# Selection stage of a two-block transformer kernel: VectorE's steps of the top-k search dealt out over a unit's products

## The chip, the cores and the metric

The kernel runs on one NeuronCore of a Trainium2 chip. The metric is the device time of one execution in microseconds (us). TensorE (PE in the profile), VectorE (DVE), ScalarE (ACT), GpSimd (POOL) and SyncE (SP) each work through a list of instructions of their own, in order, and wait for one another at semaphores that are written by hand.

## The reference, cut to what matters

A short-convolution layer and a stick-breaking attention layer come first, and then a block with a sparse attention; only that sparse attention is touched. For each query, an indexer scores every earlier key, the 256 highest scores are kept, and softmax attention runs over those keys alone:

```python
logits = jnp.einsum('bqhd,bsd->bqhs', qib, kf_idx) * (IDX_DIM ** -0.5)      # 8 index heads of 64
score = jnp.einsum('bqhs,bqh->bqs', jax.nn.relu(logits), wb) * (N_IDX_HEADS ** -0.5)
score = jnp.where(causal[None], score, -jnp.inf)
_, sel = lax.top_k(score, k_top)                                             # k_top = 256
s = jnp.einsum('bqhgd,bqkhd->bqhgk', qg, k_sel) * (HEAD_DIM ** -0.5)         # 8 heads
p = jax.nn.softmax(s, axis=-1)
o = jnp.einsum('bqhgk,bqkhd->bqhgd', p, v_sel)
```

There are 2048 queries in 16 blocks of 128 (`Q_BLOCK`).

## The kernel before, in words

**The stage.** `phase_select_attend` (about 2250 to 2910 us of the span) goes through the 16 blocks in the order 0, 1, 4, 6, 8, 10, 12, 14, 15, 13, 11, 9, 7, 5, 3, 2; "block n" is from here on the n-th in this order. Blocks 0 to 15 have 128, 256, 640, 896, 1152, 1408, 1664, 1920, 2048, 1792, 1536, 1280, 1024, 768, 512 and 384 keys. A block has four slots, one for each pair of heads (`pair` 0 to 3), and a slot has one unit for each group of 512 keys: one unit in blocks 0, 1, 14 and 15, two in 2, 3, 12 and 13, three in 4, 5, 10 and 11, four in 6 to 9. Every engine's program is a loop over the units `u`.

**The products.** `share(u)` lists the products of PE in a unit, of two kinds: `attend` products (scores of a head of a later slot, 1.6 slots ahead) and `index` products (indexer scores of the block three ahead). They go to five PSUM banks `pr` in turn: a product can start when the one five before it has been taken out of its bank. DVE takes out an `attend` product with `mask` (L3254: adds the bias that hides unselected keys and takes the row's minimum); ACT takes out an `index` product with `rectify` (L3111), into one of three `relu` buffers, which DVE adds to the block's `score` (L3232, L3235, `add_score`) before it is free.

**What follows a mask.** Of the masks of one head the last one counts here: behind it ACT does `raise_e` (L3102, the exponential), and in the next unit `leave` (L3119), which empties the PSUM buffers `turn`. PE's unit is: two `turn_over` (L3521, transposes, which want `raise_e` and a free `turn` buffer), the products (L3499, L3500), and `weigh` (L3535) for the unit before, which in a block's first unit wants ACT's `leave_outputs` (L3125). ACT's unit is: `leave` twice, `rectify`, `raise_e`, and then its steps of the search.

**The search.** The 256 best scores of a row are found by counting how many lie over a guessed level, four counts on ACT (`count_signs`, L3159 to L3165; its last one in pair 2) and two or four on DVE (`count_at`, L3277 to L3282), two blocks ahead (`soon`). One block ahead (`now`) DVE ends it: `find_edge` (L3293, L3297, waits for `lacking` of POOL), `drop_above` (L3305), twice `best_eight` (L3314, L3317) and `mark_eight` (L3322), `check_selection` (L3379: reads a flag that POOL writes), `set_bias` (L3329). `in_quarter` says in which unit a step stands: `find_edge` at the start of pair 0, the first `best_eight` at its first quarter, the first `mark_eight` at its third; the second ones at 0 and 2 quarters of pair 1, check and bias at its third; the counts in pair 3. `divide` (L3396) multiplies the finished outputs by `spread`, which a DMA of SP brings in the first unit of pair 1. In DVE's loop all these stand behind the unit's last product: first `divide`, then the steps.

Of the kernel before, what the change touches and what calls it, by code (L numbers as in the profile page):

```python
# [2623 lines left out]
def phase_select_attend(nc, sem, p_t, rot_hi, rot_lo, bit_int, bit_val, half_powers, rank_row, inverse_t, mix_t, ident, space, w_out):  # L2624
# [15 lines left out]
    ON_ACT = COUNTS // 2  # L2640
# [31 lines left out]
    def groups_of(s):  # L2672
        return parts(s // PAIRS)
# [7 lines left out]
    steered = [b for b in selecting if b - 2 in blocks and keys(b - 2) >= LONG]  # L2681
# [62 lines left out]
    def share(u):  # L2744

        if u < 0:
            return [p for at, p in timed if at < 0]
        s, g = units[u]
        steps = len(groups_of(s))
        return [p for at, p in timed if at >= 0 and int(at) == s and int((at - s) * steps) == g]  # L2750
# [13 lines left out]
    def in_quarter(u, pair, quarter):  # L2764

        s, g = units[u]
        return s % PAIRS == pair and quarter * len(groups_of(s)) // 4 == g

    def first_step(u, pair):
        return units[u][0] % PAIRS == pair and units[u][1] == 0  # L2770

    def block_of(u):
        return units[u][0] // PAIRS

    def to_select(u, ahead):
        b = block_of(u) + ahead
        return b if b in selecting else None
# [23 lines left out]
    with ExitStack() as ctx:  # L2801
# [423 lines left out]
        def _(dve):  # L3225
            def add_score(qb, h, m):
                at, n = sums(qb)[m]
                a = adds[qb, h, m]
                dve.wait_ge(relu_done, relus[qb, h, min(2 * m + 1, len(parts(qb)) - 1)] + 1)
                w, s = w_idx[:, ORDER[qb], h:h + 1], score[:, qb % AHEAD, at:at + n]  # L3230
                if h == 0:
                    ins = nc.vector.tensor_scalar(s, relu[:, a % R_DEEP, 0:n], w, None, ALU.mult)  # L3232
                else:
                    dve.wait_ge(scored, a + 1 - len(sums(qb)))
                    ins = nc.vector.scalar_tensor_tensor(s, relu[:, a % R_DEEP, 0:n], w, s, ALU.mult, ALU.add)  # L3235
                ins.then_inc(scored, 1)
# [161 lines left out]
            def split_weights(k):  # L3398
                dve.wait_ge(space.out_w_hi_done, k + 1)
                nc.vector.tensor_tensor(space.out_w_lo[k][:], space.out_w_raw[k][:], space.out_w_hi[k][:].bitcast(F32), ALU.subtract).then_inc(space.out_w_lo_done, 1)  # L3400

            dve.wait_ge(wi_left, 1)

            waiting = []
            for u in range(-1, U):
                if u >= 0:
                    while waiting:
                        add_score(*waiting.pop(0))
                    if first_step(u, 3):
                        invert(block_of(u))  # L3410
                for kind, qb, h, m in share(u):
                    if kind == "attend":
                        mask(qb, h, m)
                    elif m % 2 or m == len(parts(qb)) - 1:
                        waiting.append((qb, h, m // 2))
                        if len(waiting) == R_DEEP:
                            add_score(*waiting.pop(0))
                if u < 0:
                    continue
                qb, now, soon = block_of(u), to_select(u, 1), to_select(u, 2)  # L3420
                if first_step(u, 1) and 0 < qb < LAST:
                    divide(qb - 1)
                if in_quarter(u, 0, 0) and now:
                    find_edge(now)
                    drop_above(now)
                if in_quarter(u, 0, 1) and now:
                    best_eight(now, 0)
                if in_quarter(u, 0, 3) and now:
                    mark_eight(now, 0)
                if in_quarter(u, 1, 0) and now:  # L3430
                    best_eight(now, 1)
                if in_quarter(u, 1, 2) and now:
                    mark_eight(now, 1)
                if in_quarter(u, 1, 3) and now:
                    dve.wait_ge(bits_in, 64)
                    check_selection(now)
                    set_bias(now)
                for k, (pair, quarter) in enumerate(((1, 3), (2, 2 if three_steps(soon) else 1))):
                    if in_quarter(u, pair, quarter) and soon in steered:
                        flatten(soon, 1 + k)  # L3440
                for k, (pair, quarter) in enumerate(((3, 0), (3, 2)) if soon in steered else ((3, 0), (3, 1), (3, 2), (3, 3))):
                    if in_quarter(u, pair, quarter) and soon:
                        count_at(soon, ON_ACT + k)
                if units[u][1] == 0:
                    for k in weights_at.get(divmod(units[u][0], PAIRS), ()):
                        split_weights(k)
                for t in range(2):
                    if first_step(u, t) and qb == LAST:
                        dve.wait_ge(space.out_m_in[t], 48)
                        nc.vector.tensor_tensor(space.out_m[:, t], space.out_m[:, t], space.out_g[:, t], ALU.mult).then_inc(space.out_gated, 1)  # L3450
# [361 lines left out]
```

## Time and profile before

| | us |
|---|---|
| three runs, median | 3098.11 |
| three runs, lowest and highest | 3097.19, 3100.33 |
| the profiled execution | 3096.28 |
| its span (first to last instruction) | 3094.4 |
| DVE busy in the span | 2241.3 (72%), 3273 instructions |
| ACT busy | 1629.2 (53%) |
| PE busy | 2959.2 (96%), granted clock 0.982 of full speed on average |

Times in the rows below are counted from the start of the span. "Idle before" is time in which the engine had nothing running, put down to the instruction that released it.

### The profile page before, as it was taken

How to read it: one execution, taken by the hardware profiler on the slowest of the kernel's cores; microseconds unless marked ns; L12 is line 12 of the kernel's file. 1: busy time of each engine (PE TensorE's matmuls, PEld its weight loads, DVE VectorE, ACT ScalarE, POOL GpSimd, SP SyncE). 2: the span in 40 equal slices, each digit the busy share in tenths (PEclk: the TensorE clock that was granted, in tenths of full speed). 3: DMA queues.
4: the chain of work that ended last, by engine and by line, in shares of the span. 5: the costliest groups of instructions: out<-in, count | busy, mean ns of one | idle time of the engine just before them, and what ended most of it. 6: DMA issues, size and time to landing. Idle time of an engine off the chain costs nothing. (4 is left out here: it accounts for less than half of the span.)

```text
span 3094.4 us, 48393 instructions
## 1 busy us (share of the span) xinstructions
PE 2959.2 (96%) x17512; PEld 2371.5 (77%) x17512; DVE 2241.3 (72%) x3273; ACT 1629.2 (53%) x2919; POOL 286.5 (9%) x673
## 2 busy tenths in 40 slices
PE   6999999999999999999999999999977899999899
PEld 5888888888878886777777788888756677777687
DVE  8888977766576757898879765534368998888553
ACT  5344422232454546777768533221278898888510
POOL 0000000000000001111100000000012333233100
PEclk8999999999999999999999999999989999999999
DMA  4434422257764423111116344232561111111774
GB/s 123 124 106 118 153 79 68 68 183 246 217 171 140 174 100 113 33 29 56 46 56 225 99 136 136 89 128 80 131 137 45 25 32 29 25 39 39 165 225 138
DMA packets 375234, 334.66 MB, mean 108 GB/s; under 512 B 97274, under 2 KB 328186, under 8 KB 368972
## 3 DMA queue, kind: packets, MB, share of 16 engines
q1 hardware_dynamic: 368676, 294.73, 33.2%
q0 software_dynamic: 5600, 36.51, 3.4%
q8 instruction: 143, 2.34, 0.3%
q14 instruction: 95, 0.78, 0.1%
q10 hardware_dynamic: 720, 0.31, 0.0%
HBM read 212.84 MB, written 108.68 MB: 104 GB/s over the span
## 5 line engine op out<-in xcount | busy, mean ns | idle before, releaser
L678 PE MATMUL p_oa_acc<-s_h_a_hi,s_mx_w_hi 128*128 128x512 f32 x744 | 291.8, 392 | 10.9 <-DVE s_h_a_lo L420 9.4
L325 ACT ACTIVATE s_mx_w_hi<-s_mx_raw 128x512 fp32r<-128x512 f32 x224 | 138.5, 628 | 310.0 <-PE p_oa_acc L678 237.6
L678 PE MATMUL p_oa_acc<-s_h_a_lo,s_mx_w_hi 128*128 128x512 f32 x744 | 290.6, 391 | 0.0
L678 PE MATMUL p_oa_acc<-s_h_a_hi,s_mx_w_lo 128*128 128x512 f32 x744 | 290.6, 391 | 0.0
L1784 DVE TENSOR_TENSOR_SCAN s_st_prod<-s_st_soft,s_st_prod 128x512 f32<-128x512 f32 x192 | 234.6, 1268 | 15.1 <-ACT s_st_soft L1710 15.1
L1710 ACT ACTIVATE s_st_soft<-p_st_z 128x512 f32<-128x512 f32 (+3 forms) x320 | 153.5, 534 | 111.2 <-PE p_st_z L1837 110.7
L3521 PE MATMUL p_sa_turn<-s_ident,s_sa_arg 128*128 128x128 f32 x1088 | 165.8, 289 | 41.0 <-ACT s_sa_prob L3119 22.5
L462 DVE TENSOR_TENSOR s_mx_w_lo<-s_mx_raw,s_mx_w_hi 128x512 fp32r<-128x512 f32 x224 | 153.0, 683 | 53.9 <-ACT s_mx_w_hi L325 52.5
L2610 PE MATMUL p_pr_ps<-s_h_hi,s_pr_w_hi 128*128 128x512 f32 (+1 forms) x680 | 183.1, 390 | 0.9 <-DVE s_pr_w_lo L2466 0.6
L2610 PE MATMUL p_pr_ps<-s_h_hi,s_pr_w_lo 128*128 128x512 f32 (+1 forms) x680 | 182.9, 389 | 0.0
L2610 PE MATMUL p_pr_ps<-s_h_lo,s_pr_w_hi 128*128 128x512 f32 (+1 forms) x680 | 182.9, 389 | 0.0
L3521 PEld LDWEIGHTS p_sa_turn<-s_ident,s_sa_arg 128*128 128x128 f32 x1088 | 120.9, 145 | 78.1 <-issue 52.3
L3102 ACT ACTIVATE s_sa_arg<-s_sa_arg,s_sa_low_top 128x128 f32<-128x128 f32 (+15 forms) x128 | 155.1, 1213 | 47.7 <-DVE s_sa_low_top L3254 47.2
L678 PEld LDWEIGHTS p_oa_acc<-s_h_a_hi,s_mx_w_hi 128*128 128x128 f32 x744 | 140.3, 189 | 41.2 <-issue 12.3
L3111 ACT ACTIVATE s_sa_relu<-p_sa_pr 128x512 f32<-128x512 f32 (+3 forms) x304 | 154.3, 562 | 23.4 <-DVE s_sa_score L3235 12.3
L3235 DVE SCALAR_TENSOR_TENSOR s_sa_score<-s_sa_relu,s_sa_w_idx,s_sa_score 128x1024 f32<-128x1024 f32 (+7 forms) x154 | 153.7, 1021 | 12.5 <-ACT s_sa_relu L3111 11.5
L678 PEld LDWEIGHTS p_oa_acc<-s_h_a_hi,s_mx_w_lo 128*128 128x128 f32 x744 | 140.4, 189 | 29.2
L678 PEld LDWEIGHTS p_oa_acc<-s_h_a_lo,s_mx_w_hi 128*128 128x128 f32 x744 | 140.4, 189 | 29.0
L3535 PE MATMUL p_sa_o_sum<-s_sa_prob,s_sa_v_nat 128*64 128x128 f32 x2176 | 158.8, 286 | 3.6 <-ACT s_sa_o L3125 3.6
L3535 PEld LDWEIGHTS p_sa_o_sum<-s_sa_prob,s_sa_v_nat 128*64 128x64 f32 x2176 | 119.4, 140 | 54.6 <-issue 46.1
L1855 PE MATMUL p_st_turn<-s_ident,s_st_prod 128*128 128x128 f32 x1088 | 157.2, 282 | 3.2 <-DVE s_st_prod L1784 3.1
L3119 ACT ACTIVATE s_sa_prob<-p_sa_turn 128x512 f32<-128x512 f32 (+3 forms) x320 | 153.4, 536 | 10.7 <-PE p_sa_turn L3521 10.1
(457 smaller groups left out, 7360.1 us busy)
## 6 DMA issues: line engine op xcount, KB each, us to landing
s_mx_raw<-in_w_in_a SPq DMA_DIRECT2D x128, 256.0 KB, 3.9
s_pb_ada<-in_w_ada SPq DMA_DIRECT2D x16, 768.0 KB, 6.9
s_pr_raw<-in_w_in SPq DMA_DIRECT2D x21, 512.0 KB, 6.2
s_pr_work<-s_pr_stage SPq DMA_DIRECT2D x38, 256.0 KB, 4.4
d_rot_hi<-s_pr_rot POOLq DMA_DIRECT2D x9, 1024.0 KB, 4.2
d_rot_lo<-s_pr_stage POOLq DMA_DIRECT2D x9, 1024.0 KB, 6.3
d_y_t<-s_mx_y SPq DMA_DIRECT2D x16, 512.0 KB, 5.6
s_oa_y_raw<-d_y_t SPq DMA_DIRECT2D x16, 512.0 KB, 7.4
```

The lines of the kernel that those rows point to most:

```text
L462: nc.vector.tensor_tensor(w_lo[:, m], raw[g % 2][:, m], w_hi[:, m].bitcast(F32), ALU.subtract).then_inc(lo_done, 1)
L678: ins = nc.tensor.matmul(bank, w[:, m, k, :], a[:, m, k, :], start=(k == 0 and n == 0), stop=(k == KH - 1 and n == 2))
L1710: nc.scalar.activation(soft[:, u % DEEP, s, 0:n], z[u % 2 * 2 + s][:, 0:n], ACT.Sigmoid, scale=-SCALE).then_inc(softened, 1)
L1784: nc.vector.tensor_tensor_scan(prod[:, b, s, 0:n][:, ::-1], back, back, carry, ALU.mult, ALU.bypass).then_inc(multiplied, 1)
L1855: ins = nc.tensor.transpose(turn[i % 2][:, c:c + P], prod[:, u % DEEP, s, c:c + P], ident[:])
L2610: ins = nc.tensor.matmul(ps[b % 2][0:cols, t * 512:(t + 1) * 512], w[b % 2][:, k, 0:cols], a[:, k, t * 512:(t + 1) * 512], start=(k == 0 a ...
L3102: nc.scalar.activation(row, row, ACT.Exp, scale=-1.0, bias=low_top[:, s % DEEP, side, len(parts(qb)) - 1:len(parts(qb))], accum_out=total[ ...
L3111: nc.scalar.activation(relu[:, a % R_DEEP, half:half + n], pr[p % BANKS][:, 0:n], ACT.Relu).then_inc(relu_done, 1)
L3119: nc.scalar.activation(prob[:, u % P_DEEP, side, 0:w], turn[turn_of["prob", u, side] % 2][:, 0:w], ACT.Copy).then_inc(p_ready, 1)
L3235: ins = nc.vector.scalar_tensor_tensor(s, relu[:, a % R_DEEP, 0:n], w, s, ALU.mult, ALU.add)
L3521: ins = nc.tensor.transpose(turn[i % 2][:, c:c + P], arg[:, s % DEEP, side, at + c:at + c + P], ident[:])
L3535: ins = nc.tensor.matmul(o_ps[side * HD:side * HD + HD, pair * P:pair * P + P], v_nat[:, (at + c) // P, kv * HD:kv * HD + HD], prob[:, u % ...
```

## The change

`behind_product` turns the quarter of a step into a number of products of its unit, and a new function `select(u, n, of)` emits the steps that are due behind the n-th of `of` products. It is called behind each product in DVE's loop, so that steps stand between the masks and additions of a unit, where they all stood behind them. The steps, their operands, their semaphores and their order among themselves are the same, and so are the other engines' programs. `divide` and `flatten` stay at the end of the unit, and so stand behind the steps now.

```diff
+    def behind_product(u, quarter, of):
+
+        s, g = units[u]
+        groups = len(groups_of(s))
+        return -(-of * min(4, (quarter + 1) * groups - 4 * g) // 4)
...
+            def select(u, n, of):
+
+                def due(pair, quarter):
+                    return in_quarter(u, pair, quarter) and behind_product(u, quarter, of) == n
+
+                now, soon = to_select(u, 1), to_select(u, 2)
+                if due(0, 0) and now:
+                    find_edge(now)
+                    drop_above(now)
+                if due(0, 1) and now:
+                    best_eight(now, 0)
+                if due(0, 3) and now:
+                    mark_eight(now, 0)
+                if due(1, 0) and now:
+                    best_eight(now, 1)
+                if due(1, 2) and now:
+                    mark_eight(now, 1)
+                if due(1, 3) and now:
+                    dve.wait_ge(bits_in, 64)
+                    check_selection(now)
+                    set_bias(now)
+                for k, (pair, quarter) in enumerate(((3, 0), (3, 2)) if soon in steered else ((3, 0), (3, 1), (3, 2), (3, 3))):
+                    if due(pair, quarter) and soon:
+                        count_at(soon, ON_ACT + k)
...
-                for kind, qb, h, m in share(u):
+                made = share(u)
+                for n, (kind, qb, h, m) in enumerate(made):
                     if kind == "attend":
                         mask(qb, h, m)
                     elif m % 2 or m == len(parts(qb)) - 1:
                         waiting.append((qb, h, m // 2))
                         if len(waiting) == R_DEEP:
                             add_score(*waiting.pop(0))
+                    if u >= 0:
+                        select(u, n + 1, len(made))
                 if u < 0:
                     continue
+                if not made:
+                    select(u, 0, 0)
...
                 if first_step(u, 1) and 0 < qb < LAST:
                     divide(qb - 1)
-                if in_quarter(u, 0, 0) and now:
-                    find_edge(now)
...
```

In a slot of four units every quarter ends a unit, so that blocks 6 to 9 only see `divide` and the second `best_eight` change places, and blocks 10 and 11 too; in blocks 4 and 5 `find_edge` and `drop_above`, the second `best_eight` and one count go ahead of the unit's last mask.

On DVE, the second half of the unit of block 1, pair 1, before. `s_sa_arg` rows are `mask`, `s_sa_score` rows `add_score`, MAX and `s_sa_listed` are `best_eight`, MATCH_REPLACE is `mark_eight`, `s_sa_o` is `divide`, TENSOR_LOAD the check:

```order
L3254 ISA s_sa_arg,s_sa_low_top<-p_sa_pr2,s_sa_bias 128x256
L3254 ISA s_sa_low_top 128x1
L3254 ISA s_sa_arg,s_sa_low_top<-p_sa_pr1,s_sa_bias 128x256
L3254 ISA s_sa_low_top 128x1
L3235 SCALAR_TENSOR_TENSOR s_sa_score<-s_sa_relu,s_sa_w_idx,s_sa_score 128x1024
L3235 SCALAR_TENSOR_TENSOR s_sa_score<-s_sa_relu,s_sa_w_idx,s_sa_score 128x128
L3396 TENSOR_TENSOR s_sa_o<-s_sa_o,s_sa_spread 128x512
L3314 MAX s_sa_best<-s_sa_place 128x8
L3317 SCALAR_TENSOR_TENSOR s_sa_listed<-s_sa_beyond,s_sa_best 128x8
L3322 MATCH_REPLACE s_sa_place<-s_sa_listed,s_sa_place 128x656
L3379 TENSOR_LOAD s_sa_reported
```

And with the change (its lines stand six further down):

```order
L3260 ISA s_sa_arg,s_sa_low_top<-p_sa_pr2,s_sa_bias 128x256
L3260 ISA s_sa_low_top 128x1
L3320 MAX s_sa_best<-s_sa_place 128x8
L3323 SCALAR_TENSOR_TENSOR s_sa_listed<-s_sa_beyond,s_sa_best 128x8
L3260 ISA s_sa_arg,s_sa_low_top<-p_sa_pr1,s_sa_bias 128x256
L3260 ISA s_sa_low_top 128x1
L3328 MATCH_REPLACE s_sa_place<-s_sa_listed,s_sa_place 128x656
L3241 SCALAR_TENSOR_TENSOR s_sa_score<-s_sa_relu,s_sa_w_idx,s_sa_score 128x1024
L3241 SCALAR_TENSOR_TENSOR s_sa_score<-s_sa_relu,s_sa_w_idx,s_sa_score 128x128
L3385 TENSOR_LOAD s_sa_reported
```

The search of eight stands between the two masks, `mark_eight` ahead of the additions, and `divide` has left for a place behind the bias.

On DVE, the first unit of block 12, pair 3, with the counts for block 14 (`s_sa_count`, `s_sa_go_d`, `s_sa_guess`), before:

```order
L3254 ISA s_sa_arg,s_sa_low_top<-p_sa_pr2,s_sa_bias 128x512
L3254 ISA s_sa_low_top 128x1
L3254 ISA s_sa_arg,s_sa_low_top<-p_sa_pr4,s_sa_bias,s_sa_low_top 128x256
L3254 ISA s_sa_low_top 128x1
L3277 TENSOR_SCALAR s_sa_junk_d,s_sa_count<-s_sa_score,s_sa_guess 128x512
L3280 TENSOR_SCALAR s_sa_go_d<-s_sa_count,s_sa_width 128x1
L3282 TENSOR_SCALAR s_sa_guess<-s_sa_go_d,s_sa_width,s_sa_guess 128x1
```

With the change:

```order
L3260 ISA s_sa_arg,s_sa_low_top<-p_sa_pr2,s_sa_bias 128x512
L3260 ISA s_sa_low_top 128x1
L3283 TENSOR_SCALAR s_sa_junk_d,s_sa_count<-s_sa_score,s_sa_guess 128x512
L3286 TENSOR_SCALAR s_sa_go_d<-s_sa_count,s_sa_width 128x1
L3288 TENSOR_SCALAR s_sa_guess<-s_sa_go_d,s_sa_width,s_sa_guess 128x1
L3260 ISA s_sa_arg,s_sa_low_top<-p_sa_pr4,s_sa_bias,s_sa_low_top 128x256
L3260 ISA s_sa_low_top 128x1
```

A whole count now stands ahead of the head's last mask.

On DVE, the unit of block 14, pair 1, before:

```order
L3254 ISA s_sa_arg,s_sa_low_top<-p_sa_pr3,s_sa_bias 128x512
L3254 ISA s_sa_low_top 128x1
L3254 ISA s_sa_arg,s_sa_low_top<-p_sa_pr4,s_sa_bias 128x512
L3254 ISA s_sa_low_top 128x1
L3396 TENSOR_TENSOR s_sa_o<-s_sa_o,s_sa_spread 128x512
L3314 MAX s_sa_best<-s_sa_place 128x8
L3317 SCALAR_TENSOR_TENSOR s_sa_listed<-s_sa_beyond,s_sa_best 128x8
L3322 MATCH_REPLACE s_sa_place<-s_sa_listed,s_sa_place 128x400
L3379 TENSOR_LOAD s_sa_reported
```

With the change, from the unit's second search of eight to the first mask of pair 2:

```order
L3320 MAX s_sa_best<-s_sa_place 128x8
L3323 SCALAR_TENSOR_TENSOR s_sa_listed<-s_sa_beyond,s_sa_best 128x8
L3260 ISA s_sa_arg,s_sa_low_top<-p_sa_pr4,s_sa_bias 128x512
L3260 ISA s_sa_low_top 128x1
L3328 MATCH_REPLACE s_sa_place<-s_sa_listed,s_sa_place 128x400
L3385 TENSOR_LOAD s_sa_reported
...
L3335 TENSOR_SCALAR s_sa_bias<-s_sa_place 128x384
L3402 TENSOR_TENSOR s_sa_o<-s_sa_o,s_sa_spread 128x512
L3260 ISA s_sa_arg,s_sa_low_top<-p_sa_pr0,s_sa_bias 128x512
```

`divide`, which waits for a DMA, stood ahead of the search's last steps and now stands behind the bias.

## Rows read from the trace of the kernel before

**Rows 1.** Windows: stretch, length, then busy PE, PEld, DVE, ACT, POOL, PEclk, DMA.

```profile
2300.00:2400.00 100.00, 76.31 (x479) 59.42 (x477) 84.29 (x182) 86.88 (x195) 23.46 (x48) 0.91 0.23 51
2600.00:2700.00 100.00, 96.94 (x828) 76.63 (x827) 88.07 (x179) 88.61 (x148) 29.37 (x77) 1.00 0.14 31
```

**Rows 2.** Waits from 2270 to 2870 us: total, times, longest.

```profile
PE p_sa_turn L3521 <- ACT s_sa_prob L3119: 20.7, 35, 1.9
PE p_sa_pr L3499 <- DVE s_sa_low_top L3254: 20.0, 11, 4.1
...
DVE s_sa_arg L3254 <- PE p_sa_pr L3500: 41.3, 55, 1.8
...
ACT s_sa_arg L3102 <- DVE s_sa_low_top L3254: 36.7, 36, 2.1
```

**Rows 3.** Timeline of block 1, pair 1: start, duration, instruction, idle before.

```profile
2296.92 0.42 DVE L3254 CUSTOM_DVE_ANT_0 s_sa_arg<-p_sa_pr,s_sa_bias 128x256 f32<-128x256 f32 x1 [1.37 <-PE p_sa_pr L3500]
...
2300.47 0.83 DVE L3322 MATCH_REPLACE8 s_sa_place<-s_sa_listed,s_sa_place 128x656 f32<-128x656 f32 x1
...
2298.64 0.28 ACT L3111 ACTIVATE s_sa_relu<-p_sa_pr 128x128 f32<-128x128 f32 x1 [0.78 <-DVE s_sa_score L3235]
...
2304.66 0.50 PE L3499 MATMUL p_sa_pr<-s_sa_ki_qi_q 128*128 128x512 f32 x1 [2.91 <-ACT s_sa_relu L3111]
```

**Rows 4.** Timeline of block 2, pair 3, ACT's last count and DVE's first.

```profile
2352.54 0.39 ACT L3165 ACTIVATE s_sa_guess<-s_sa_go_a,s_sa_guess,s_sa_width 128x1 f32<-128x1 f32 x1
...
2352.21 0.62 DVE L3254 CUSTOM_DVE_ANT_0 s_sa_arg<-p_sa_pr,s_sa_bias,s_sa_low_top 128x384 f32<-128x384 f32 x1
2352.96 1.41 DVE L3277 TENSOR_SCALAR_CACHE_REDUCE s_sa_junk_d<-s_sa_score,s_sa_guess 128x1152 bf16<-128x1152 f32 x1
```

**Rows 5.** Timeline of block 3, pair 0, DVE's drop behind the last mask.

```profile
2366.74 1.42 DVE L3305 SCALAR_TENSOR_TENSOR s_sa_place<-s_sa_score,s_sa_edge 128x1152 f32<-128x1152 f32 x1
```

**Rows 6.** Timeline of block 3, pair 3, with the counts for block 5.

```profile
2398.09 0.39 ACT L3165 ACTIVATE s_sa_guess<-s_sa_go_a,s_sa_guess,s_sa_width 128x1 f32<-128x1 f32 x1
...
2401.10 0.69 DVE L3254 CUSTOM_DVE_ANT_0 s_sa_arg<-p_sa_pr,s_sa_bias 128x512 f32<-128x512 f32 x1 [1.71 <-PE p_sa_pr L3500]
...
2410.32 0.69 DVE L3254 CUSTOM_DVE_ANT_0 s_sa_arg<-p_sa_pr,s_sa_bias 128x512 f32<-128x512 f32 x1 [0.92 <-PE p_sa_pr L3500]
```

**Rows 7.** Timeline of block 4, pair 0, ACT's exponential and DVE's drop.

```profile
2418.10 1.26 ACT L3102 ACTIVATE s_sa_arg<-s_sa_arg,s_sa_low_top 128x1152 f32<-128x1152 f32 x1 [1.31 <-DVE s_sa_low_top L3254]
...
2418.20 1.68 DVE L3305 SCALAR_TENSOR_TENSOR s_sa_place<-s_sa_score,s_sa_edge 128x1408 f32<-128x1408 f32 x1
```

**Rows 8.** Timeline from block 12, pair 3, to block 13, pair 1.

```profile
2847.14 0.75 DVE L3277 TENSOR_SCALAR_CACHE_REDUCE s_sa_junk_d<-s_sa_score,s_sa_guess 128x512 bf16<-128x512 f32 x1 [0.19 <-POOL s_sa_guess L3008]
...
2848.49 0.75 DVE L3277 TENSOR_SCALAR_CACHE_REDUCE s_sa_junk_d<-s_sa_score,s_sa_guess 128x512 bf16<-128x512 f32 x1
...
2862.82 0.69 DVE L3314 MAX8 s_sa_best<-s_sa_place 128x8 f32<-128x512 f32 x1
...
2851.61 0.94 ACT L3102 ACTIVATE s_sa_arg<-s_sa_arg,s_sa_low_top 128x768 f32<-128x768 f32 x1 [1.77 <-DVE s_sa_low_top L3254]
...
2856.97 1.09 PE L3535 MATMUL p_sa_o_sum<-s_sa_prob,s_sa_v_nat 128*64 128x128 f32 x16 [2.10 <-ACT s_sa_o L3125]
...
2865.12 1.06 PE L3521 MATMUL p_sa_turn<-s_ident,s_sa_arg 128*128 128x128 f32 x8 [0.88 <-ACT s_sa_prob L3119]
```

**Rows 9.** Timeline of block 14, pairs 0 to 3.

```profile
2878.13 0.68 DVE L3254 CUSTOM_DVE_ANT_0 s_sa_arg<-p_sa_pr,s_sa_bias 128x512 f32<-128x512 f32 x1
...
2878.93 0.28 POOL L2972 TENSOR_SCALAR s_sa_over<-s_sa_lack 128x8 f32<-128x8 f32 x1
...
2885.64 0.69 DVE L3396 TENSOR_TENSOR s_sa_o<-s_sa_o,s_sa_spread 128x512 f32<-128x512 f32 x1 [2.77 <-DMA s_sa_spread<-d_inverse_t]
...
2889.88 0.72 ACT L3102 ACTIVATE s_sa_arg<-s_sa_arg,s_sa_low_top 128x512 f32<-128x512 f32 x1 [5.11 <-DVE s_sa_low_top L3254]
...
2890.75 1.11 PE L3521 MATMUL p_sa_turn<-s_ident,s_sa_arg 128*128 128x128 f32 x4 [4.50 <-ACT s_sa_arg L3102]
```

More of the change, by code:

```diff
@@ L3417, in _ @@
                             add_score(*waiting.pop(0))
+                    if u >= 0:
+                        select(u, n + 1, len(made))
                 if u < 0:
                     continue
-                qb, now, soon = block_of(u), to_select(u, 1), to_select(u, 2)
+                if not made:
+                    select(u, 0, 0)
+                qb, soon = block_of(u), to_select(u, 2)
                 if first_step(u, 1) and 0 < qb < LAST:
                     divide(qb - 1)
-                if in_quarter(u, 0, 0) and now:
-                    find_edge(now)
[L3425 to L3437, printed above, removed]
                 for k, (pair, quarter) in enumerate(((1, 3), (2, 2 if three_steps(soon) else 1))):
@@ L3440, in _ @@
                         flatten(soon, 1 + k)
-                for k, (pair, quarter) in enumerate(((3, 0), (3, 2)) if soon in steered else ((3, 0), (3, 1), (3, 2), (3, 3))):
-                    if in_quarter(u, pair, quarter) and soon:
-                        count_at(soon, ON_ACT + k)
                 if units[u][1] == 0:
```

## The prediction, made before the changed kernel ran

> **What bounds the kernel now.** I read the windows first, then the waits, then the timeline of the units in which an instruction of VectorE changes its place. The windows [rows 1] split the stage in two. In its middle (2600 to 2700, blocks of four units) PE is busy 96.94 of 100 us: PE sets the time there, and what DVE does matters only where it stops PE. At the stage's start (2300 to 2400, blocks 1 to 3) PE is busy 76.31 of 100, DVE 84.29 and ACT 86.88: none is full, and the time is set by the chain that goes round them: PE's product, DVE's mask, ACT's exponential, PE's transposes, ACT's emptying of `turn`. The end of the stage (blocks 12 to 15) is built like the start. A delay or gain there lasts: the engines' programs are in order, all feed PE in the end, and the middle has too few PE waits (3.06 of 100 us) to take much up.
>
> The waits [rows 2] show where the chain is tight. PE waits 20.7 us in 35 places for ACT's `leave` (`turn`), and 20.0 us in 11 places, up to 4.1 at once, for DVE's masks. ACT waits 36.7 us in 36 places for the last mask. Against that, DVE waits 41.3 us in 55 places for a product of PE before a mask. So the change trades two things. A step of the search that stands ahead of a unit's last mask holds back that mask, and with it ACT's 36.7 us kind of wait. The same step can fill one of DVE's 41.3 us of waits, where what it needs is there already. DVE's work for a unit is the same sum in both orders, so that nothing is won where DVE doesn't wait.
>
> **The change part by part.** Work removed and added: none. Only DVE's order changes; no other engine's list does. SP's loads behind `divide` (the next `spread`) go out later by the steps now ahead of it, with slots between them and their use, so this costs nothing; if that cover were gone, `divide` would wait longer, which is the resource of rows 9 and not elsewhere seen to be late. In blocks 6 to 11 only `divide` and MAX change places, behind all masks of the unit. The most that this can hold back is the 0.69 us of a `divide` or a MAX [rows 8, 9], on a step whose reader is a block away. I take 0, and up to 0.7 once or twice in the range.
>
> Block 1, pair 1 [rows 3]. The mask at 2296.92 waited 1.37 for its product, and MAX can now stand there. But `mark_eight` (0.83) goes ahead of the two additions, and ACT's `rectify` at 2298.64 already waited 0.78 for an addition that frees its `relu` buffer; PE then waits 2.91 at 2304.66 for ACT. I take +0.9: the 0.83 with its small load of values, which the order lists as part of the step. Bounds: 0, if the MAX moved into the 1.37 gives it back, and +1.5, if MAX (0.69 at its nearest row [rows 8]) adds to it.
>
> Block 2, pair 3 [rows 4]. ACT's last count ends at 2352.54 + 0.39 = 2352.93, and DVE's first count starts at 2352.96, so this count waits for ACT. A mask that stood ahead of it used that time; it now stands behind. That mask has two thirds of the 512-key mask's work or more, 0.69 [rows 6]: I take +0.6. Bounds 0 and +2.0 (a mask behind the count of 1.41 too). In block 0, pair 3, the counts wait for ACT's last one in either order: 0.
>
> Block 3, pair 0 [rows 5]. `find_edge` and `drop_above` (1.42, and some 0.2 for the find) go ahead of the last mask, and ACT's exponential hangs on that mask: +1.6. Lower bound 0, if PE's `weigh` covers it.
>
> Block 3, pair 3 [rows 6]. The gain: ACT's last count is ready at 2398.09 + 0.39 = 2398.48, and DVE's mask at 2401.10 waited 1.71 and the one at 2410.32 waited 0.92 for products. A count of that length (near the 1.68 of the drop in [rows 7]) fills the first and would more than fill the second. I take −1.7 and −0.9, and −0.3 for a smaller wait of the same kind: −2.9 in all. But those waits are for PE, which may come no earlier: upper bound 0, since filling a wait brings the mask forward only if DVE is the one that is behind afterwards.
>
> Block 4, pair 0 [rows 7]. ACT waited 1.31 for the mask at 2418.10 and the 1.68 of `drop_above` with its find now stand ahead of it: 1.68 + 0.2 = +1.9. Bounds 0, and +3.6 with the same thing in block 5, whose count and drop are as long; I take block 5 at 0, because the rows are denser on PE towards the middle.
>
> Block 12, pair 3, to block 13, pair 1 [rows 8]. One whole count, 2848.49 − 2847.14 = 1.35, now stands ahead of the last mask, for which ACT waits 1.77 at 2851.61, and for ACT PE waits 2.10 at 2856.97. In block 13, pair 1, it is MAX and `listed` (0.69 and nearly 0.2), ahead of the mask behind which PE waits 0.88 at 2865.12. 1.35 + 0.87 = +2.2. Bounds 0 and +2.9.
>
> Block 14 [rows 9]. `divide` waited 2.77 for its DMA (of `spread`) with the rest of the search queued behind it; behind that queue ACT waited 5.11 and PE 4.50. Now the second MAX, `mark_eight`, the check and the bias go first, in the DMA's time: −2.77. `divide` still stands ahead of pair 2's first mask, so the DMA's arrival (2885.64) stays a bound for it. I give back 0.9: find and drop now stand ahead of pair 0's second mask, and the find wants POOL's `lacking`, ready at 2878.93 + 0.28 = 2879.21, when the first mask ended at 2878.13 + 0.68 = 2878.81: 0.4; the other 0.5 is for MAX ahead of a mask for which ACT is waiting. So −1.9. Bounds −2.8 and 0.
>
> The sum: 0.9 + 0.6 + 1.6 − 2.9 + 1.9 + 2.2 − 1.9 = +2.4. Against the profiled execution (3096.28, of which 1.9 lie outside the span) this gives 3098.7. That execution lies 1.83 under the median of the runs, 3098.11, and the prediction is made for the median: **3100.5**.
>
> **A rule of the skill that speaks for a gain.** The trace says that DVE has 84.29 and 88.07 us of work in 100 [rows 1], and that PE waits for it in 11 places [rows 2]. The Trainium skill, "Perfetto Trace Analysis", section "Optimizing Scalar/DVE Operations", says that where Scalar or Vector "aren't saturated, but are causing bubbles on other engines", splitting instructions up may let work be done sooner. Its first condition is half met here, and by it the sum would be that of the first rival below.
>
> **The rivals.** *Waits filled* (faster, chance 0.15). The four waits of DVE that I can name, 1.37 + 1.71 + 0.92 [rows 3, 6] and 2.77 [rows 9], are filled, and the last masks have slack enough for what stands ahead of them: −6.8, so 3091.3. For it: DVE's 41.3 us of such waits, six times as much. Against it: each wait is for a product of PE, which doesn't come earlier by itself, and ACT's 36.7 us say that last masks have no slack.
>
> *Last masks late everywhere* (slower, 0.28). The gains of block 3 don't come (2.9 of them), for the mask behind a filled wait ends no sooner, and block 5 costs as much as block 4 (1.7), block 1 its 0.6 more and block 2 1.4 more. The sum is 2.4 + 2.9 + 1.7 + 0.6 + 1.4 = +9.0, so 3107; with block 14's gain lost too (1.9), 3109. For it: the wait on `low_top` is the largest of ACT's, and PE waits for ACT in 35 places. It decides from about +6.2 on, when half of that has come.
>
> *Absorbed* (same, part of the forecast's band). The steps moved are in the shadow of other waits: PE's waits for `turn` end where they did, the whole is within 1 us of 0, 3098. That the change does next to nothing in the blocks of the middle, by far the longest part, is sure from the order; this rival says the same of its ends.
>
> **How the numbers follow.** A measurement of this kernel can tell about 0.2%, 6.2 us, from no change: "same" is 3091.9 to 3104.3. The forecast with its bounds near and the absorbed rival lie inside: 0.57, of which the forecast itself 0.35 and the absorbed rival 0.22. Slower by more: 0.28, faster by more: 0.15. The range for 8 in 10 leaves out about one tenth on each side: 3093 below (past −5, most of the first rival and a little less), 3110 above (all terms at their dear ends but the last). The two cases in the band alone would give 3096 to 3103.
>
> **What the profile of the changed kernel would show.** Right: ACT's waits for `low_top` (36.7) grow, above all in blocks 3, 4 and 12, by 1 to 2 us at the places named, DVE's waits for products (41.3) shrink by 3 or more, PE's 4.50 at block 14's pair 2 falls to about 2.6, with `divide` behind the bias; and 2600 to 2700 keeps about 97 us of PE. Block 3, pair 3 would show masks without a wait ahead of them. Wrong: if PE's waits at the places of rows 3, 5, 7 and 8 haven't grown, the last masks had slack and the time is that of the first rival. If block 3 is no faster though DVE's waits are gone, the gain was PE's to give. A new long wait of DVE ahead of a mask, for ACT's counts, POOL or a DMA, with PE idle behind it, would be the second rival at one place, dearer than I have it.

## The result and the profile after

| | us |
|---|---|
| before, median (9 runs) | 3096.17 |
| changed, median (9 runs) | 3107.66 |
| lowest and highest, changed | 3102.65, 3110.22 |
| ratio, 95% interval | 1.0033 [1.0024, 1.0042] |
| profiled execution of the changed kernel | 3110.20, span 3108.4 |

The kernel is slower: by 11.5 us at these medians, by 0.33% in the ratio. The forecast had 3100.5, +2.4 on its starting value.

**Windows** of the kernel after, columns as in [rows 1]:

```profile
2300.00:2400.00 100.00, 79.92 (x475) 61.86 (x475) 81.20 (x176) 84.50 (x194) 22.29 (x48) 0.84 0.23 51
2600.00:2700.00 100.00, 96.72 (x822) 76.29 (x821) 88.41 (x171) 89.23 (x147) 30.89 (x84) 1.00 0.14 31
```

The middle is what it was. At the start PE shows more busy time (79.92 against 76.31) for about as many matmuls (475 against 479), because its granted clock was 0.84 in this stretch and not 0.91: busy time grew without work.

**Waits** from 2270 to 2870 us, the same four as in [rows 2]:

```profile
PE p_sa_turn L3539 <- ACT s_sa_prob L3125: 20.9, 34, 3.4
PE p_sa_pr L3517 <- DVE s_sa_low_top L3260: 10.9, 8, 2.8
...
DVE s_sa_arg L3260 <- PE p_sa_pr L3518: 49.4, 61, 3.1
...
ACT s_sa_arg L3108 <- DVE s_sa_low_top L3260: 43.8, 38, 3.1
```

Three of these speak to the change. ACT's wait for last masks grew from 36.7 to 43.8. PE's wait for masks fell from 20.0 to 10.9, its longest from 4.1 to 2.8. DVE's wait for products did not shrink but grew, from 41.3 to 49.4: a step that fills one wait makes another elsewhere.

**A ruler.** ACT's exponential (L3102, L3108 after) runs 128 times in both kernels, twice for each pair. I take the start of a pair's second one, counted from the first of all, and subtract the kernel before. The rows of ACT's timeline for block 4, pair 1, in the kernel after:

```profile
2419.88 1.26 ACT L3108 ACTIVATE s_sa_arg<-s_sa_arg,s_sa_low_top 128x1152 f32<-128x1152 f32 x1 [2.50 <-DVE s_sa_low_top L3260]
```

In the kernel before it is 2418.10 [rows 7], and the first ones start at 2258.5 and 2258.4: 2419.88 − 2258.51 − (2418.10 − 2258.41) = +1.7. Done for all, with blocks and pairs named by the head that the exponential belongs to. Its mask stands in an earlier slot of DVE's loop: the exponentials of block 2, pair 0, and of block 4, pair 0, show DVE's units of block 1, pair 3, and of block 3, pair 3.

| exponential | after, against before |
|---|---|
| block 1, pair 0 | 0.0 |
| block 2, pair 0 | +4.9 |
| block 2, pair 2 | +1.2 |
| block 4, pair 0 | +4.0 |
| block 4, pair 1 | +1.7 |
| block 5, pair 2 | +7.3 |
| block 6, pair 0 to block 12, pair 0 | +7.1 to +7.0 |
| block 14, pair 1 | +8.3 |
| block 15, pair 0 | +4.8 |
| block 15, pair 3 (the last) | +9.8 |
| end of the span | +13.9 |

So blocks 6 to 11 carry the shift through unchanged. The start of the stage costs 7, blocks 12 and 13 cost 1.3, block 14 gives back 3.5, block 15 takes 5 more, and 4 more are lost after the last exponential, which no rival had. The profiled execution lies 2.5 over the median of its kernel, and this table is one trace against one: not all of each entry is the change's, as shown further down.

### The profile page after: what moved, and what is told of

It is laid out like the page before. It is cut to its first block and busy times, and to the rows that moved or that the text cites. A ratio compares the mean times of both kernels' runs of the same rounds, so it can differ in the third digit from the quotient of the medians.

```text
span 3108.4 us, 48393 instructions
## 1 busy us (share of the span) xinstructions
PE 2966.4 (95%) x17512; PEld 2375.9 (76%) x17512; DVE 2238.2 (72%) x3273; ACT 1629.0 (52%) x2919; POOL 280.1 (9%) x673
## 5 line engine op out<-in xcount | busy, mean ns | idle before, releaser
L678 PE MATMUL p_oa_acc<-s_h_a_hi,s_mx_w_hi 128*128 128x512 f32 x744 | 291.1, 391 | 11.8 <-DVE s_h_a_lo L420 9.4
L3108 ACT ACTIVATE s_sa_arg<-s_sa_arg,s_sa_low_top 128x128 f32<-128x128 f32 (+15 forms) x128 | 155.0, 1212 | 61.5 <-DVE s_sa_low_top L3260 58.3
L1855 PEld LDWEIGHTS p_st_turn<-s_ident,s_st_prod 128*128 128x128 f32 x1088 | 116.2, 141 | 54.8 <-issue 48.3
```

The costliest lines, as they stand in the source:

```text
L678: ins = nc.tensor.matmul(bank, w[:, m, k, :], a[:, m, k, :], start=(k == 0 and n == 0), stop=(k == KH - 1 and n == 2))
L1855: ins = nc.tensor.transpose(turn[i % 2][:, c:c + P], prod[:, u % DEEP, s, c:c + P], ident[:])
L3108: nc.scalar.activation(row, row, ACT.Exp, scale=-1.0, bias=low_top[:, s % DEEP, side, len(parts(qb)) - 1:len(parts(qb))], accum_out=total[ ...
```

## The experiments

All kernels have one addition to the changed code, a function `dealt` that says for a step whether it stands among the products (new) or behind `divide` at the unit's end (as before):

```diff
-                    return in_quarter(u, pair, quarter) and behind_product(u, quarter, of) == n
+                    if not in_quarter(u, pair, quarter):
+                        return False
+                    if dealt(u, pair, quarter):
+                        return behind_product(u, quarter, of) == n
+                    return n is None
...
                     divide(qb - 1)
+                select(u, None, 0)
```

"Over before" is the difference to the median of the kernel before on the same chip, in the same rounds.

### Three parts that make up the whole

First all of it but block 14 (`return b < 14`), expected:

> The change, except that in block 14 all steps of the search and divide stand as before. Theory A (last masks held back in blocks 1 to 5 and 12 to 13 cost some 8 us, and what block 14 gains is taken back by its transfers): the exponentials run 7 us late in the middle and 8.3 late at block 14, and the time is 8 to 10 us over before, near that of the full change. Theory B (the swap in block 14 costs by itself, since the last loads land later): the time is 6 to 8 over before and clearly, by 3 or more, under the full change (11.5 over before).

Measured: 3102.48 against 3095.60, +6.9, ratio 1.0023 [1.0015, 1.0032].

Block 14 alone (`return b == 14`), expected:

> The kernel before, with the new order in block 14 alone. Theory A: the exponentials of block 14's end and block 15 start come 3.5 us earlier, but the gate's product of block 15 waits for its DMA as much longer, so the time is within 1.5 us of before. Theory B: 3 to 5 us over before. My prediction's own step (the gain lasts): 1.9 under before.

Measured: 3099.18, +3.6, ratio 1.0011 [1.0002, 1.0020]. Between them the two parts hold: 6.9 + 3.6 = 10.5 of about 11. Theory B was right about size, and my prediction's −1.9 for block 14 has the wrong sign.

The counts alone (`return pair == 3`):

> The kernel before, with only the counts (pair 3 of a block) dealt out. If counts ahead of the last mask carry the loss: 4 or more over before. If they fill waits, as the prediction had it for block 3: 2 to 3 under before there, against 0.6 and 1.35 lost in blocks 2 and 12, in all within 1 of before. By the exponentials of the changed kernel (up 1.81 at block 3's pair 3, down 2.36 after it) I expect +1.

Measured: 3091.42, −4.2, ratio 0.9983 [0.9974, 0.9992]. None of the expectations had it: this is a gain, larger than I gave it.

All other steps of blocks 0 to 13 (`return pair < 3 and b < 14`):

> The kernel before, with only find, drop, the searches of eight, their marks, check and bias of blocks 0 to 13 dealt out. Theory A: this carries most of the loss, 5 to 8 over before, above all in blocks 4 and 5, where the exponentials of the changed kernel fell back by 5 us. If it is 3 or less, the counts or the two together carry it.

Measured: 3107.99, +12.4, ratio 1.0039 [1.0027, 1.0051], well over the 5 to 8 expected. The three parts give −4.2 + 12.4 + 3.6 = +11.8, the whole +11.5.

The exponentials of the counts' run fall 3.6 at block 2, pair 1, and 3.9 at block 4, pair 1, and rise by 2.6 and 0.2 one place earlier: −1.0 for the counts of block 1, pair 3, and −3.6 for those of block 3, pair 3. The latter in the counts' run (timeline, PE's row, then DVE's):

```profile
2405.54 0.50 PE L3526 MATMUL p_sa_pr<-s_sa_k_hi,s_sa_ki_qi_q 128*128 128x512 f32 x1 [1.87 <-DVE s_sa_low_top L3260]
...
2399.96 0.69 DVE L3260 CUSTOM_DVE_ANT_0 s_sa_arg<-p_sa_pr,s_sa_bias 128x512 f32<-128x512 f32 x1
...
2400.57 1.68 DVE L3283 TENSOR_SCALAR_CACHE_REDUCE s_sa_junk_d<-s_sa_score,s_sa_guess 128x1408 bf16<-128x1408 f32 x1
...
2402.73 2.08 DVE L3241 SCALAR_TENSOR_TENSOR s_sa_score<-s_sa_relu,s_sa_w_idx,s_sa_score 128x1024 f32<-128x1024 f32 x2
2404.72 0.75 DVE L3260 CUSTOM_DVE_ANT_0 s_sa_arg<-p_sa_pr,s_sa_bias,s_sa_low_top 128x512 f32<-128x512 f32 x1
...
2407.82 0.69 DVE L3260 CUSTOM_DVE_ANT_0 s_sa_arg<-p_sa_pr,s_sa_bias 128x512 f32<-128x512 f32 x1
```

In the kernel before, the same stretch was (PE's row, then DVE's):

```profile
2408.95 0.80 PE L3499 MATMUL p_sa_pr<-s_sa_k_hi,s_sa_ki_qi_q 128*128 128x512 f32 x1 [4.14 <-DVE s_sa_low_top L3254]
...
2401.72 1.68 DVE L3277 TENSOR_SCALAR_CACHE_REDUCE s_sa_junk_d<-s_sa_score,s_sa_guess 128x1408 bf16<-128x1408 f32 x1
...
2403.99 1.68 DVE L3277 TENSOR_SCALAR_CACHE_REDUCE s_sa_junk_d<-s_sa_score,s_sa_guess 128x1408 bf16<-128x1408 f32 x1
...
2406.16 2.07 DVE L3235 SCALAR_TENSOR_TENSOR s_sa_score<-s_sa_relu,s_sa_w_idx,s_sa_score 128x1024 f32<-128x1024 f32 x2
2408.14 0.74 DVE L3254 CUSTOM_DVE_ANT_0 s_sa_arg<-p_sa_pr,s_sa_bias,s_sa_low_top 128x512 f32<-128x512 f32 x1
```

Both counts of the unit and two additions stood in a row between the masks at 2401.10 and 2408.14, and PE, with all its banks full, waited 4.14 for the second. Dealt out, one count stands ahead of the mask at 2399.96 and one behind it, and PE's wait is 1.87. DVE's own waits are gone too: in the kernel before the masks at 2399.03, 2401.10 and 2410.32 waited 0.34, 1.71 and 0.92 for their products ([rows 6] has the last two), and in the counts' run no mask of this stretch waits. From the instruction behind the additions ahead of it (2397.69 before, 2396.54 now) to the mask at 2416.81 before and 2412.03 now, DVE does the same work in 15.5 us instead of 19.1. That is the 3.6: DVE set the pace there, and the time that it had stood idle was won.

In block 1, pair 3, the first count stands ahead of the last mask and waits 2.27 for ACT's last count; the exponential behind that mask is the one that rises by 2.6. Behind it PE's wait of 3.01 for a mask at 2324.29 in the kernel before is gone, and the balance is the −1.0. Two more of PE's waits for masks fell, from 3.42 to 1.72 (at 2289.60 before) and from 3.98 to 2.59 (at 2365.80), but the exponentials there end up only 0.2 earlier: a shorter wait of PE alone was no gain.

### Which step costs, and how much of itself

No step ahead of its unit's last mask, block 14 as before:

```diff
+        last_mask = max([n + 1 for n, p in enumerate(share(u)) if p[0] == "attend"], default=0)
+        return max(last_mask, -(-of * min(4, (quarter + 1) * groups - 4 * g) // 4))
...
+                return pair < 3 and b < 14
```

> As the run with find, drop, eights, marks and bias of blocks 0 to 13 dealt out (12 over before), but no step ahead of its unit's last mask: only in block 1 do some stand ahead of the unit's trailing additions, and divide stands behind the steps in all blocks. Theory (steps ahead of a last mask cost, and divide's place is free): within 1.5 of before. Rival (divide's place, or a step ahead of additions, costs): 3 or more over before; the exponentials would show it in block 1 or evenly over the blocks.

Measured: 3102.76, +7.9, ratio 1.0027 [1.0017, 1.0036]. The rival was right, and it needed a second run to say which half. `divide` behind the steps in blocks 1 to 13, all else as before:

```diff
-                if first_step(u, 1) and 0 < qb < LAST:
+                if qb == 14 and first_step(u, 1):
                     divide(qb - 1)
                 select(u, None, 0)
+                if first_step(u, 1) and 0 < qb < 14:
+                    divide(qb - 1)
```

> The kernel before, with divide behind the search's steps in the units of blocks 1 to 13, and nothing else. The prediction took this for nothing. If that holds: within 1.5 of before, and the 7.9 that the run without steps ahead of last masks lost belong to block 1, whose steps stood ahead of the additions there. Rival (divide's place costs, through SP's loads queued behind it): 4 or more over before.

Measured: 3094.06, −1.0, ratio 1.0000 [0.9991, 1.0009]. `divide`'s place is free. What remains of the other kernel's edit is block 1, where steps stood behind the masks but ahead of the additions. Its timeline there, ACT's row, PE's row, and DVE's between:

```profile
2303.56 0.28 ACT L3118 ACTIVATE s_sa_relu<-p_sa_pr 128x128 f32<-128x128 f32 x1 [2.65 <-DVE s_sa_score L3242]
...
2304.38 0.44 PE L3549 MATMUL p_sa_turn<-s_ident,s_sa_arg 128*128 128x128 f32 x2 [2.97 <-ACT s_sa_arg L3109]
...
2300.32 0.82 DVE L3321 MAX8 s_sa_best<-s_sa_place 128x8 f32<-128x640 f32 x1
...
2301.45 0.82 DVE L3329 MATCH_REPLACE8 s_sa_place<-s_sa_listed,s_sa_place 128x656 f32<-128x656 f32 x1
2302.20 1.54 DVE L3242 SCALAR_TENSOR_TENSOR s_sa_score<-s_sa_relu,s_sa_w_idx,s_sa_score 128x1024 f32<-128x1024 f32 x2
```

`rectify` waits 2.65 for an addition, against 0.78 in [rows 3]; ACT's exponential is queued behind `rectify`, and PE waits 2.97 for it. The exponentials of this run are 4.0 late by block 1's end. In its profiled execution (3101.34) that is all of the loss (its span from the first exponential is 3.9 longer than before's); its runs spread from 3098.21 to 3109.08, and where the other 4 of the median come from is open.

The steps of block 4 and block 5 alone (`return pair < 3 and b in (4, 5)`). This puts find and drop ahead of one last mask in each block, and the second `best_eight` ahead of another; the two expectations that follow price only the first of these:

> Find and drop moved ahead of one mask in block 4 (1.9 us of work) and in block 5 (2.2), MAX ahead of divide there, and nothing else. Priced as the prediction did it, 1.9 in block 4 and 0 in block 5: 2 over before. Theory now (PE is full enough that a late mask is passed on in full, in both blocks, and more than once): 4 to 10 over before, since the exponentials of the run with all ends lost 10 us between block 3's last unit and block 5's second.

Measured: 3102.71, +7.8, ratio 1.0028 [1.0017, 1.0039]. In block 5 alone (`return pair < 3 and b == 5`):

> Find and drop (2.2 us) ahead of one mask of block 5 alone, which the prediction took for nothing. The two blocks together cost 7.8, and the exponentials say 2.6 for block 4 and 5 for block 5: 4 to 6 over before. If each costs its own length once: 2.

Measured: 3100.74, +5.7, ratio 1.0022 [1.0013, 1.0031]. So 4.2 us of DVE work ahead of two masks of block 5 (find and drop 2.2, the search of eight 2.0) cost 5.7; the difference of 2.1 for block 4 is not resolved, since the intervals of the two runs overlap. The exponentials say +4.0 for block 5 and +2.7 for block 4. Find and drop of block 5 in this last run (rows of DVE, ACT and PE):

```profile
2467.28 1.95 DVE L3311 SCALAR_TENSOR_TENSOR s_sa_place<-s_sa_score,s_sa_edge 128x1664 f32<-128x1664 f32 x1
2469.15 0.61 DVE L3260 CUSTOM_DVE_ANT_0 s_sa_arg<-p_sa_pr,s_sa_bias,s_sa_low_top 128x384 f32<-128x384 f32 x1
...
2469.81 1.47 ACT L3108 ACTIVATE s_sa_arg<-s_sa_arg,s_sa_low_top 128x1408 f32<-128x1408 f32 x1 [2.16 <-DVE s_sa_low_top L3260]
2471.28 0.57 ACT L3131 ACTIVATE s_sa_o<-p_sa_o_sum 128x512 f32<-128x512 f32 x1
...
2471.90 1.17 PE L3562 MATMUL p_sa_o_sum<-s_sa_prob,s_sa_v_nat 128*64 128x128 f32 x16 [2.87 <-ACT s_sa_o L3131]
```

In the kernel before, ACT waited 0.32 for this mask and PE 1.03 for ACT's `leave_outputs`:

```profile
2467.82 1.47 ACT L3102 ACTIVATE s_sa_arg<-s_sa_arg,s_sa_low_top 128x1408 f32<-128x1408 f32 x1 [0.32 <-DVE s_sa_low_top L3254]
...
2469.92 1.09 PE L3535 MATMUL p_sa_o_sum<-s_sa_prob,s_sa_v_nat 128*64 128x128 f32 x16 [1.03 <-ACT s_sa_o L3125]
```

ACT's wait grew by 1.84, and PE's by 1.84 too: handed on in full, through an exponential of 1.47 and the emptying queued behind it. The next exponentials are 1.7 late. Then the second search of eight takes its share (rows of DVE and ACT, this run):

```profile
2482.86 0.74 DVE L3260 CUSTOM_DVE_ANT_0 s_sa_arg<-p_sa_pr,s_sa_bias,s_sa_low_top 128x512 f32<-128x512 f32 x1
...
2483.53 1.89 DVE L3320 MAX8 s_sa_best<-s_sa_place 128x8 f32<-128x1664 f32 x1
...
2485.57 0.62 DVE L3260 CUSTOM_DVE_ANT_0 s_sa_arg<-p_sa_pr,s_sa_bias,s_sa_low_top 128x384 f32<-128x384 f32 x1
...
2486.23 1.47 ACT L3108 ACTIVATE s_sa_arg<-s_sa_arg,s_sa_low_top 128x1408 f32<-128x1408 f32 x1 [2.88 <-DVE s_sa_low_top L3260]
```

In the kernel before, the search stood behind this mask:

```profile
2481.06 0.62 DVE L3254 CUSTOM_DVE_ANT_0 s_sa_arg<-p_sa_pr,s_sa_bias,s_sa_low_top 128x384 f32<-128x384 f32 x1
...
2482.20 1.89 DVE L3314 MAX8 s_sa_best<-s_sa_place 128x8 f32<-128x1664 f32 x1
...
2481.72 1.47 ACT L3102 ACTIVATE s_sa_arg<-s_sa_arg,s_sa_low_top 128x1408 f32<-128x1408 f32 x1 [0.36 <-DVE s_sa_low_top L3254]
```

ACT's wait is 2.88 instead of 0.36, and the exponential 4.2 late instead of 1.7. Of these 2.5, 1.8 come between the two masks, where the search now stands; the other 0.7 were there when it began. These 0.7 go with TensorE's clock. The windows of 10 us of this run, then of before:

```profile
2460.00:2470.00 10.00, 9.04 (x62) 6.99 (x60) 10.00 (x21) 5.71 (x11) 3.54 (x5) 1.00 0.10 26
2470.00:2480.00 10.00, 7.66 (x58) 6.37 (x59) 7.18 (x14) 9.94 (x19) 3.04 (x13) 0.83 0.01 2
```

```profile
2470.00:2480.00 10.00, 9.51 (x79) 7.17 (x80) 9.82 (x16) 9.94 (x20) 5.03 (x16) 1.00 0.01 2
```

Behind the long wait the granted clock is 0.83 of full speed in these 10 us, where it had been 1.00: part of the time at 1.2 GHz instead of 2.4. PE does 58 matmuls there against 79. In the full change it is otherwise. PE waits 1.86 at this place (at 2475.85), and the 10 us behind that wait are

```profile
2475.85:2485.85 10.00, 9.44 (x79) 7.35 (x80) 8.30 (x15) 9.94 (x20) 4.97 (x13) 1.00 0.01 2
```

Its exponentials go from +5.8 to +7.3 there, 1.4 with the clock at 1.00 against 2.5 at 0.83, and the search adds 1.8 between its two masks as well. So the clock is worth about 1.1 in the run of block 5 alone and nothing in the full change, whose block 5 costs 3.2 (from +4.0 at block 4, pair 3, to +7.3 at block 5, pair 2). All three traces in which PE waits 2.87 here (this run, the one of blocks 4 and 5, and the one of all ends) have 0.83 in the 10 us behind it; the two with a wait of 1.86 and the kernel before with 1.03 have 1.00.

### Block 14 and its transfers

The new order in block 14, and SP's last loads of `w_out` behind the spread instead of ahead of it:

```diff
-                for k in {13: (0, 1, 2, 3), 14: (4, 5, 6, 7)}.get(qb, ()):
+                for k in {13: (0, 1, 2, 3), 15: (4, 5, 6, 7)}.get(qb, ()):
...
+                return b == 14
```

> The new order in block 14 alone, and SP sends its last four loads of w_out (512 KB each) only behind the transfer of block 14's 1/sum and its spread, where they went out ahead of it. Theory (the gain of block 14 is taken back by a pile of transfers: the 4 KB transfer of 1/sum lands 17.8 us after its issue, behind w_out's loads, and the gate's loads land late beside them): the 1/sum lands in 4 us or less, the gate's wait of 3.9 us in block 15 falls below 1, the last exponential keeps its 3.5 to 4.3 us, and the time is 2 to 5 under before. Rival (the order of steps costs by itself, or the next stage then waits for w_out): 2 or more over before, with ACT waiting for w_out in the next stage.

Measured: 3094.01, −0.9, ratio 0.9994 [0.9985, 1.0003]: the 3.6 are gone, the hoped-for gain isn't there. The 1/sum still took 10.6 us to land, so that `w_out`'s loads are not the only ones in its way, and my 4 us were wrong. The loads late, and nothing else:

> The kernel before, with w_out's last loads late and nothing else. With the new order in block 14 this gave 0.9 under before, against 3.4 over without it. If the late loads are a gain by themselves: 2 or more under before. If they only repair what block 14's order does to the transfers: within 1 of before.

Measured: 3097.45, +2.4, ratio 1.0011 [1.0002, 1.0020]. By itself the edit costs; it only helps where the new order stands. In its trace DVE waits 2.87 and 2.93 for the gate's transfers in block 15, as if what one transfer gave up another took; why the sum is worse stays open.

What the new order in block 14 runs into shows in block 15 and after it. DVE's rows of the run with block 14 alone, and PE's first row of the next stage:

```profile
2901.50 1.23 DVE L3477 TENSOR_TENSOR s_oc_m_raw<-s_oc_m_raw,s_oc_g_raw 128x1024 f32<-128x1024 f32 x1 [3.90 <-DMA s_oc_g_raw<-d_p_t]
...
2909.43 0.69 DVE L3402 TENSOR_TENSOR s_sa_o<-s_sa_o,s_sa_spread 128x512 f32<-128x512 f32 x1 [2.50 <-DMA s_sa_spread<-d_inverse_t]
...
2910.59 0.74 PE L3722 MATMUL p_oc_acc<-s_oc_w_ki,s_oc_m_hi 128*128 128x512 f32 x1 [3.09 <-PEq L2807]
```

In the kernel before the first two waits are 0.67 and none, and PE's is 0.49. The gate's wait by itself is not the new order's: the counts' run, with the old one, waits 3.31 for it at 2896.59. The transfers of that time, from 2885 to 2912 us before and from 2890 to 2920 after the full change (the last number is the median time from issue to landing):

```profile
s_oc_w_raw<-in_w_out SPq DMA_DIRECT2D x4, 512.0 KB, 5.3
s_oc_m_raw<-d_mix_t POOLq DMA_DIRECT2D x2, 512.0 KB, 8.8
s_oc_g_raw<-d_p_t POOLq DMA_DIRECT2D x4, 256.0 KB, 9.7
```

```profile
s_oc_w_raw<-in_w_out SPq DMA_DIRECT2D x4, 512.0 KB, 9.7
s_oc_m_raw<-d_mix_t POOLq DMA_DIRECT2D x2, 512.0 KB, 11.6
s_oc_g_raw<-d_p_t POOLq DMA_DIRECT2D x4, 256.0 KB, 13.3
```

SP's loads hang on `divide`, POOL's on the bias and the first mask of pair 2. Before, `divide` came first and SP's loads went out 3.3 us ahead of POOL's (2886.78 and 2890.03). Now the bias comes first and they go out together (2895.33 and 2895.07), and both land late. From the last exponential to the end of the span it is 192.5 in the full change and 192.7 in block 14 alone; it is 188.0 to 189.6 in the other traces (one at 191.1), those with block 14's new order and late loads among them (188.0, 188.1 and 188.7). So the cost of some 4 us goes with the new order and goes away with the late loads; by which of the waits it reaches the end is not shown.

### Versions that keep the good part

Counts, block 14 and late loads together (`return pair == 3 or b == 14`):

> The two parts that look good together: counts dealt out (4.2 under before by themselves), new order in block 14, and w_out's last loads late. If they add up: 6 to 9 under before. If block 14's gain cannot be kept: 0 to 4 under.

Measured: 3089.82, −5.1, ratio 0.9981 [0.9971, 0.9990]. And with the gate's second product one mask later in block 15:

```diff
-                    if first_step(u, t) and qb == LAST:
+                    if first_step(u, 2 * t) and qb == LAST:
```

> Counts dealt out, the new order in block 14, w_out's last loads late, and the gate's second product behind the last mask of block 15 rather than ahead of it. If the wait for the gate's transfer is what keeps block 14's gain from lasting: 1.5 to 3 under the same without the last part (5.1 under before), so 6.5 to 8 under before. If the end of the stage is set by the transfers themselves: no better than 5.1 under before.

Measured: 3088.70, −6.4, ratio 0.9981 [0.9971, 0.9990]. Both beat the two kernels of this case; their intervals lie on that of the counts alone (−4.2), so that only the counts' gain is shown.

## Why the prediction came out as it did

The direction of the sum was right, and the time lay in the range, but the measured time is the one of the second rival, not of the forecast: +11.5 against +2.4. That the rival's number came is in part luck: its costs in blocks 1 and 5 came, but block 3's gain, which it took away, came as well, block 2's +1.4 did not last, and block 14's +3.6 is more than it had. By steps (where it doesn't say "measured", from the exponentials of one trace):

| step | predicted | shown |
|---|---|---|
| block 1 | +0.9 | +2.1 in the exponentials of the ends' run; 4.0 with steps right ahead of the additions |
| block 1, pair 3 | not in the sum | −1.0 (+2.6, then −3.6) |
| block 2, pair 3 | +0.6 | +0.2 (+2.1, then −1.9) |
| block 3, pair 0 | +1.6 | +1.3, then −0.6 |
| block 3, pair 3 | −2.9 | −3.6 |
| block 4 | +1.9 | +2.7 |
| block 5 | 0 (to +1.7) | +5.7 measured alone (+4.0 in its exponentials); +3.2 in the full change |
| blocks 12, 13 | +2.2 | +1.3; −0.7 with the same order in the run of all but block 14 |
| block 14 | −1.9 | +3.6 measured |
| blocks 6 to 11, `divide` | 0 | 0 |

- **Block 5 is the step that failed in size.** "I take block 5 at 0, because the rows are denser on PE towards the middle" had it the wrong way round: where PE is dense, a late mask has nowhere to go. Its wait for `leave_outputs` was already 1.03 in the kernel before, and in the run of block 5 alone it grew by the whole 1.84. The upper bound, one length of find and drop, was too low as well, since the second search of eight stands ahead of a last mask there too (1.8 more), which the sum priced in block 13 and not here; the same holds in block 4 (1.0 of its 2.7). In the run of block 5 alone the clock added 1.1.
- **Block 14 failed in sign.** Its −2.77 rested on a single row of one execution, the `divide` waiting for its DMA [rows 9]. In the nine traces with the old order in block 14, among them the kernel before, that wait is 2.77 at most, and none in three of them. In these three the exponentials come 3.5 to 3.6 earlier by block 15 with the old order, as much as in the full change, so that those 3.5 are nothing that the new order gave. And the prediction followed DVE, ACT and PE there, but not the transfers behind the two steps that changed places: SP's loads of `w_out` go out behind `divide`, and it gave them no price.
- **The counts.** Block 3, pair 3, was right in kind: DVE's waits there were filled, its masks stand without a wait, and the gain is 3.6 for 2.9. The upper bound of 0, "those waits are for PE, which may come no earlier", did not bite. Block 1, pair 3, with its four counts, was left out of the sum without a reason, and there stands what the prediction named as a sign of being wrong: a new wait of DVE, of 2.27, for ACT's counts ahead of a mask. It did not become a loss. Block 12's count cost +1.5 in one exponential of the counts' run and nothing two heads later.
- **What held:** blocks 6 to 11 within 0.2 us over 300 us; `divide`'s place free; find and drop in block 4 at +1.6 for their 1.9; ACT's wait for `low_top` up; PE's 4.50 in block 14 gone (0.37 in its place), more than forecast. That DVE's waits would shrink by 3 or more did not hold; they grew by 8, though those of block 3 went.

The Trainium skill, "Perfetto Trace Analysis", section "Optimizing Scalar/DVE Operations", says that breaking up instructions may let work be done sooner where Scalar or Vector are not saturated but cause bubbles on other engines. Here no instruction is broken up; whole steps are dealt out between others. Taken so, the counts agree with it (−4.2, where PE had waited 4.14 for DVE). The steps of blocks 4 and 5 cost 7.8, and from 2409 to 2531 us PE had no wait for a mask in the kernel before.

## What to carry to other kernels

Look for the stretch where the engine to be reordered both stands idle and is waited for, and move work into exactly that idle time; leave alone the work that has nobody waiting behind it. List every step that an edit puts ahead of a hand-over: in blocks 4 and 5 each of the four cost 1.0 to 1.8 us for its 1.8 to 2.2, and more where TensorE's clock fell behind the wait. Before a gain is claimed from a wait on a transfer, look whether a second trace has it.

## What was not expected of the hardware

**The clock falls by chance too.** Kernels with the same instructions at a place differ there. Windows of 16 us at the same distance from the first exponential (block 4), of the kernel before, of the run with `divide` behind, and of block 14 with late loads, all three with the same order in that block up to `divide`:

```profile
2428.40:2444.40 16.00, 13.59 (x105) 10.96 (x105) 15.28 (x29) 14.60 (x28) 8.67 (x19) 1.00 0.22 54
```

```profile
2428.80:2444.80 16.00, 13.59 (x99) 10.95 (x98) 14.17 (x26) 14.26 (x27) 7.19 (x15) 0.89 0.21 51
```

```profile
2428.84:2444.84 16.00, 13.60 (x86) 10.68 (x86) 12.73 (x24) 13.54 (x26) 6.48 (x14) 0.79 0.22 51
```

PE's busy time is the same and its matmuls are 105, 99 and 86; the exponentials fall back by 0, 1.3 and 2.8 there. PE's wait inside the window is the same too: 2.41, 2.41 and 2.40. Eleven of the thirteen other traces, the full change among them, fall back by 1.3 to 2.8 against the kernel before at this place, some of them (block 14 alone, for one, by 1.6) with its order there: 1.3 of the 7 us at the start of the stage may be of this kind. So a shift of one or two us in one trace, where PE has just waited, is no proof of anything.

**A small transfer can be the slow one.** The 1/sum of 4 KB was issued at 2890.95 in the kernel before and its reader on SP waited 12.8 us for it, beside 4 MB of loads; in block 14 alone it was 17.8.
